# Sink attention with scores from stacked high and low parts, one key projection, and VectorE's probabilities behind the next pair's scores

**Profile.** One profiled execution on the slowest core, in us unless ns is written; L12 is line 12 of the kernel. 1 busy time (PEld: TensorE's weight loads), 2 busy tenths in 40 slices (PEclk: granted clock), 3 DMA queues, 4 the chain that ended last, 5 costly groups with the idle time before them and its releaser, 6 DMA issues.

```text
span 2023.4 us, 24604 instructions
## 1 busy us (share of the span) xinstructions
PE 1963.8 (97%) x9830; PEld 1645.7 (81%) x9830; DVE 1372.6 (68%) x1954; ACT 828.8 (41%) x1307; POOL 231.7 (11%) x234
## 2 busy tenths in 40 slices
PE   8999999999999999999999999999999999999997
PEld 6888887788888888888888888778888878888786
DVE  5477766997798667756754874555555567787774
ACT  5233334542233345544332443444344444544442
POOL 2133221003211320010000001100000101001011
PEclk9999999999999999999999999999999989999998
DMA  5211123336444431123444332311111323332331
GB/s 183 74 58 62 53 63 103 132 129 220 166 151 146 151 110 42 32 79 140 156 146 141 139 115 94 104 63 42 42 34 40 116 75 122 94 136 80 139 94 53
DMA packets 60963, 208.40 MB, mean 103 GB/s; under 512 B 6832, under 2 KB 7152, under 8 KB 59696
## 3 DMA queue, kind: packets, MB, share of 16 engines
q1 hardware_dynamic: 53296, 193.19, 28.6%
q10 hardware_dynamic: 7552, 13.64, 1.9%
HBM read 196.31 MB, written 10.49 MB: 102 GB/s over the span
## 4 chain that ended last, share of the span: by engine, by line
PE 79%; DVE 12%; ACT 5%; issue 3%; POOL 1%; DMA 0%; ACTq 0%; DVEq 0%; SPq 0%
PE PS L324 20%; PE PS L328 20%; PE PS L327 20%; PE PS L436 3%; DVE wlo L1881 2%; PE PS L935 2%; PE PS L331 1%; PE PS L334 1%; PE PS L335 1%; ACT whi L1198 1%; PE PS L924 1%; PE PS L687 1%; PE PS L728 1%; DVE col_f L2102 1%; PE PS L544 1%
## 5 line engine op out<-in xcount | busy, mean ns | idle before, releaser
L324 PE MATMUL PS<-nhi,whi 128*128 128x512 f32 x1456 | 589.6, 405 | 15.5 <-DVE wlo L1881 3.4
L328 PE MATMUL PS<-nhi,wlo 128*128 128x512 f32 x1456 | 571.3, 392 | 0.0
L327 PE MATMUL PS<-nlo,whi 128*128 128x512 f32 x1456 | 570.4, 392 | 0.0
L1881 DVE TENSOR_TENSOR wlo<-raw,whi 128x1024 fp32r<-128x1024 f32 x291 | 368.5, 1276 | 176.2 <-ACT whi L1198 175.1
L1198 ACT ACTIVATE whi<-raw 128x1024 fp32r<-128x1024 f32 x291 | 303.5, 1053 | 207.4 <-PE PS L324 132.9
L324 PEld LDWEIGHTS PS<-nhi,whi 128*128 128x128 f32 x1456 | 275.9, 189 | 77.6 <-issue 9.7
L328 PEld LDWEIGHTS PS<-nhi,wlo 128*128 128x128 f32 x1456 | 275.1, 189 | 59.7
L327 PEld LDWEIGHTS PS<-nlo,whi 128*128 128x128 f32 x1456 | 275.9, 190 | 51.9 <-issue 1.0
L2731 POOL TENSOR_TENSOR diag<-diag,sqb 128x512 f32<-128x512 f32 (+1 forms) x56 | 73.6, 1314 | 778.2 <-ACT sqb L1207 695.7
L324 PE MATMUL PS<-hh_f,whi 128*128 128x512 f32 x352 | 137.2, 390 | 0.0
L328 PE MATMUL PS<-hh_f,wlo 128*128 128x512 f32 x352 | 137.0, 389 | 0.0
(11 more groups left out here) (358 smaller groups left out, 3366.7 us busy)
## 6 DMA issues: line engine op xcount, KB each, us to landing
raw<-in_stream SPq DMA_DIRECT2D x291, 512.0 KB, 3.5
aw_f<-in_ada SPq DMA_DIRECT2D x48, 512.0 KB, 4.4
rows<-sd_f ACTq DMA_DIRECT2D x32, 256.0 KB, 2.3
rows_h<-rows SPq DMA_DIRECT2D x8, 1024.0 KB, 6.1
wd_f<-in_decay ACTq DMA_DIRECT2D x16, 256.0 KB, 3.0
hT<-in_xT SPq DMA_DIRECT2D x8, 256.0 KB, 7.5
out<-hT SPq DMA_DIRECT2D x8, 256.0 KB, 2.0
wd_f<-in_filt_out ACTq DMA_DIRECT2D x8, 128.0 KB, 3.1
```

The costliest lines, as they stand in the source:

```text
L324: op = e.matmul(out, hi, xh, start=first, stop=False)
L327: e.matmul(out, hi, xl, start=False, stop=False)
L328: return e.matmul(out, lo, xh, start=False, stop=last)
L1881: e.tensor_tensor(m.wlo[:, c % HL, :], m.raw[:, c % RAW, :], m.whi[:, c % HL, :].bitcast(F), SUB).then_inc(*s.w_lo.tick(c))
```

**Old kernel.**

| | us |
|---|---|
| time, median of 3 runs (2024.80 to 2028.76) | 2025.62 |
| the profiled execution's own time | 2025.27 |
| its span | 2023.4 |
| TensorE matmul (PE) busy | 1963.8 (97%) |
| TensorE weight load (PEld) busy | 1645.7 (81%) |
| VectorE (DVE) busy | 1372.6 (68%) |
| ScalarE (ACT) busy | 828.8 (41%) |
| GpSimd (POOL) busy | 231.7 (11%) |
| chain that ended last, share of PE | 79% |
| the same, share of DVE / ACT | 12% / 5% |

**Reference program.**

```python
def swa_sink_attention(x, k, v, w_q, sinks, w_o):
    b_, s_, _ = x.shape
    nb = s_ // WINDOW
    q = (x @ w_q).reshape(b_, nb, WINDOW, ATT_KV_HEADS, ATT_GROUP, ATT_HEAD_DIM)
    ...
    kb, vb = band(k), band(v)
    scores = jnp.einsum('bnqkgd,bnskd->bnkgqs', q.astype(F32), kb.astype(F32)) * ATT_HEAD_DIM ** -0.5
    ...
    scores = scores - slopes[:, :, None, None] * dist.astype(F32)
    scores = jnp.where(valid[None, :, None, None], scores, -jnp.inf)
    ...
    m = jnp.maximum(jnp.max(scores, axis=-1, keepdims=True), sink)
    e = jnp.exp(scores - m)
    probs = e / (jnp.sum(e, axis=-1, keepdims=True) + jnp.exp(sink - m))
    out = jnp.einsum('bnkgqs,bnskd->bnqkgd', probs, vb.astype(F32))
    return out.reshape(b_, s_, ATT_Q_HEADS * ATT_HEAD_DIM).astype(x.dtype) @ w_o
```

**Patch.** The keys are projected once, both heads side by side, scaled into `kt`, and split into a high part `kh` and a low part `kl`, each head's parts in both halves of the partitions. The queries of a pair are scaled into `qt`; `qs` holds, for each head, its high part in its own 64 partitions and its low part in the other 64. Scores are then two fp32r matmuls accumulated in PSUM: `qs` by `kh`, and `qs` by `kl`. Block 0 handles only its own 128 keys. On VectorE a pair's probabilities come behind the next pair's scores, and the order of projection tiles on TensorE is new: one chain of tiles runs three ahead, and three instead of two output tiles of the output projection are begun early. ScalarE takes a pair's four copies of transposed probabilities first and then the next pair's eight exponentials in one run, where before the two were interleaved.

```diff
...
-        a.kz = p("kz", [128, 2, 2, T + 128])
+        a.kh, a.kl = p("kh", [128, 2, T], FR), p("kl", [128, 2, T], FR)
         a.vz = p("vz", [128, 4, 2, 2, 128])
-        a.qb = p("qb", [128, 2, T])
+        a.qt = p("qt", [128, 2, T])
+        a.qs = p("qs", [128, 2, 2, T], FR)
         a.s = p("s", [128, 2, 8, 256])
         a.pt = p("pt", [128, 4, 512])
-        a.dist = p("dist", [128, 2, 256])
+        a.kt = a.pt[:, 0, :]
+        a.dist = p("dist", [128, 256])
...
-SWA_TILES = [2, 2, 2, 2, 1, 1, 1, 1, 1]
-SWA_AHEAD = [7, 0, 0, 1, 1, 1, 1, 1, 1]
+SWA_LEAD = 3
+SWA_TILES = [4, 0, 1, 0, 0, 0, 1, 2, 0]
+SWA_BEGUN = [0] * 6 + [1] * 7 + [0] + [2] * 7
+SWA_AHEAD = [KD] * 7 + [11, 10]
+head_keys = lambda blk: slice(128, 256) if blk == 0 else slice(0, 256)
...
-        for n in range(2):
-            run(project(n, "kv", n, ("kv", n), khi, klo, lambda: q.wait_ge(*s.h.at("down0", 1, 6 + n)), ready))
+        run(project(0, "kv", 0, ("kv",), khi, klo, lambda: q.wait_ge(*s.h.at("down0", 1, 6)), ready))
...
-                    q.wait_ge(*s.h.at("down0", 1, blk))
-                q.wait_ge(*s.taken_v.at("wq", i))
-                q.wait_ge(*s.taken_v.at("kz", kv, 1))
+                    q.wait_ge(*s.h.at("down0", 1, 7 if blk == 1 else blk))
+                q.wait_ge(*s.made_a.at("qh", i, 1))
+                q.wait_ge(*s.made_v.at("ql", i, 1))
+                q.wait_ge(*s.made_a.at("kh", kv, 1))
+                q.wait_ge(*s.made_v.at("kl", kv, 1))
+                ks = slice(128 * max(blk - 1, 0), 128 * blk + 128)
                 for x in range(2):
-                    op = e.matmul(B[blk][:, 256 * x:256 * x + 256], a.qb[:, z, 128 * blk:128 * blk + 128],
-                                  a.kz[:, kv, x, 128 * blk:128 * blk + 256], start=True, stop=True)
+                    out = B[blk][:, 256 * x:256 * x + 256][:, head_keys(blk)]
+                    rows = a.qs[:, z, x, 128 * blk:128 * blk + 128]
+                    e.matmul(out, rows, a.kh[:, kv, ks], start=True, stop=False)
+                    op = e.matmul(out, rows, a.kl[:, kv, ks], start=False, stop=True)
                 op.then_inc(*s.sc_mm.tick("s", i, blk))
...
-                for j in range(4):
+                for j in range(4) if blk else (1, 3):
                     q.wait_ge(*s.made_v.at("pn", i, 2 * blk + j // 2))
                     op = e.transpose(b[:, 128 * j:128 * j + 128],
...
-        begun = [out(i) for i in range(2)]
-
-        def begin(todo):
-            for i in todo:
+        begun = [out(i) for i in range(3)]
+
+        def begin():
+            for i in SWA_BEGUN:
                 next(begun[i])
                 yield

+        pr = chain(value_rows(), *[proj(i) for i in range(2, KD)], begin())
         none = iter(())
         for i in range(-1, KD):
             x = softmax(i + 1) if i + 1 < KD else none
+            y = values(i) if i >= 0 else none
             if i < 0:
-                pr = value_rows()
-            elif i + 2 < KD:
-                pr = proj(i + 2)
-            else:
-                pr = begin([0] * 6 if i == KD - 2 else [1] * 7 + [0])
-            y = values(i) if i >= 0 else none
+                for _ in range(4):
+                    next(pr)
             for _ in range(5):
                 next(x, None)
-                if i < 0:
-                    next(pr, None)
-            for n in SWA_TILES:
-                for _ in range(n):
-                    next(pr, None)
-                next(y, None)
-                next(x, None)
-            for g in (y, x, pr):
+            if i < 0:
+                for _ in range(KD - 4 + SWA_LEAD):
+                    next(pr)
+            else:
+                for n in SWA_TILES:
+                    for _ in range(n):
+                        next(pr)
+                    next(y, None)
+                    next(x, None)
+            for g in (y, x):
                 run(g)
+        run(pr)
         for i in range(KD):
-            run(begun[i] if i < 2 else out(i))
+            run(begun[i] if i < 3 else out(i))
...
-            for _ in range(5):
-                yield
             q.wait_ge(*s.made_v.at("nm", i))
-            if i > 1:
-                q.wait_ge(*s.made_v.at("pn", i - 2, 7))
             for j in range(8):
-                e.activation(sc[:, j, :], sc[:, j, :], ACT.Exp, bias=sm[:, 2, j:j + 1],
+                row = sc[:, j, head_keys(j // 2)]
+                e.activation(row, row, ACT.Exp, bias=sm[:, 2, j:j + 1],
                              accum_out=sm[:, 4, j:j + 1]).then_inc(*s.made_a.tick("ex", i, j))
-                if j % 2:
-                    yield
             q.wait_ge(*s.made_v.at("sd", i))
             e.activation(sm[:, 5, :], sm[:, 3, :], ACT.Exp).then_inc(*s.made_a.tick("es", i))
-            for _ in range(4):
-                yield
-
-        def values(i):
-
-            def turn(blk):
-                q.wait_ge(*s.turned.at("pt", i, blk))
-                if i:
-                    q.wait_ge(*s.valued.at("on", i - 1, blk))
-                e.activation(a.pt[:, blk, :], B[4 + blk % 2], ACT.Copy).then_inc(*s.made_a.tick("pt", i, blk))
-
-            turn(0)
-            yield
-            for blk in range(4):
-                if blk < 3:
-                    turn(blk + 1)
-                    yield
-                yield
+
+        def turn(i, blk):
+            q.wait_ge(*s.turned.at("pt", i, blk))
+            if i:
+                q.wait_ge(*s.valued.at("on", i - 1, blk))
+            if blk:
+                op = e.activation(a.pt[:, blk, :], B[4 + blk % 2], ACT.Copy)
+            else:
+                own = lambda x: x.rearrange("p (x k c) -> p x k c", x=2, k=2)[:, :, 1, :]
+                op = e.activation(own(a.pt[:, 0, :]), own(B[4]), ACT.Copy)
+            op.then_inc(*s.made_a.tick("pt", i, blk))
+
+        def high_o(i):
             q.wait_ge(*s.valued.at("on", i, 3))
             if i == 0:
                 q.wait_ge(*s.filled.at("kvv"))
             e.activation(a.khi[:, i, :], B[6], ACT.Copy).then_inc(*s.hid_hi.tick("on", i))
+
+        def high_q(i):
+            q.wait_ge(*s.taken_v.at("wq", i))
+            if i > 1:
+                q.wait_ge(*s.sc_mm.at("s", i - 2, 3))
+            for x in range(2):
+                ps = slice(64 * x, 64 * x + 64)
+                e.activation(a.qs[ps, i % 2, x, :], a.qt[ps, i % 2, :], ACT.Copy).then_inc(*s.made_a.tick("qh", i, x))
...
-        for n in range(2):
-            run(w.steps(KD))
-        none = iter(())
-        for i in range(-1, KD):
-            x = softmax(i + 1) if i + 1 < KD else none
-            if i < 0:
-                pr = w.steps(KD)
-            elif i + 2 < KD:
-                pr = w.steps(KD)
-            else:
-                pr = w.steps(6 if i == KD - 2 else KD)
-            y = values(i) if i >= 0 else none
-            for _ in range(5):
-                next(x, None)
-                if i < 0:
-                    next(pr, None)
-            for n in SWA_AHEAD if i >= 0 else SWA_TILES:
-                for _ in range(n):
-                    next(pr, None)
-                next(y, None)
-                next(x, None)
-            for g in (y, x, pr):
-                run(g)
-            if i < 0:
-                values_of_rows()
+        run(w.steps(KD))
+        high_q(0)
+        high_q(1)
+        for half in range(2):
+            for kv in range(2):
+                q.wait_ge(*s.taken_v.at("kv"))
+                x = kv ^ half
+                e.activation(a.kh[64 * x:64 * x + 64, kv, :], a.kt[64 * kv:64 * kv + 64, :],
+                             ACT.Copy).then_inc(*s.made_a.tick("kh", kv, half))
+        run(w.steps(SWA_AHEAD[0]))
+        softmax(0)
+        values_of_rows()
         for i in range(KD):
-            run(w.steps(1 if i < 2 else KD))
+            if i:
+                high_o(i - 1)
+            run(w.steps(SWA_AHEAD[i + 1]))
+            for blk in range(4):
+                turn(i, blk)
+            if i + 2 < KD:
+                high_q(i + 2)
+            if i + 1 < KD:
+                softmax(i + 1)
+        high_o(KD - 1)
+        for i in range(KD):
+            run(w.steps(1 if i < 3 else KD))
...
-            e.tensor_tensor(a.qb[:, i % 2, :], B[b], m.rb2[:, :], MUL).then_inc(*s.taken_v.tick("wq", i))
-
-        def proj(i):
-            yield from w.steps(KD)
-            take_q(i, 7)
-
-        def softmax(i):
-            z = i % 2
-            sc, sm = a.s[:, z], a.sm[:, z]
+            e.tensor_tensor(a.qt[:, i % 2, :], B[b], m.rb2[:, :], MUL).then_inc(*s.taken_v.tick("wq", i))
+
+        def low_q(i, x):
+            z, ps, po = i % 2, slice(64 * x, 64 * x + 64), slice(64 - 64 * x, 128 - 64 * x)
+            q.wait_ge(*s.made_a.at("qh", i, x))
+            e.tensor_tensor(a.qs[po, z, x, :], a.qt[ps, z, :], a.qs[ps, z, x, :].bitcast(F),
+                            SUB).then_inc(*s.made_v.tick("ql", i, x))
+
+        def scores(i):
+            sc = a.s[:, i % 2]
```

(170 more changed lines are left out.)

**Outcome.**

| | before | after |
|---|---|---|
| time, median | 2025.21 us (4 runs, 2023.90 to 2028.76) | 2001.41 us (4 runs, 2000.39 to 2006.37) |
| profiled execution's own time | 2025.27 us | 2006.37 us |
| its span | 2023.4 us | 2004.5 us |

What follows compares the result with a forecast made beforehand. The prediction took TensorE to bound the kernel; scores 13, key projection 5.5, transposes 2 and filled idle time 2 summed to 22.5 us saved, giving 2003 us, 8 times in 10 between 1998 and 2010.

Steps and rivals of the forecast that it cites:

- Scores: 3.46 us a pair become about 1.8, 13 us in all.: TensorE, attention pairs: 16 fp32 passes of 0.216 us become 16 stacked matmuls, saving 1.7 us a pair, 13 over eight pairs.
- The guess that had no row: TensorE, scores: a 256-column matmul typed like the weights was taken at the 0.11 us profiled for 128 columns.
- The second key projection: 5.5 us.: TensorE, key projection: dropping 24 matmuls of 0.23 us each saves 5.5 us.
- Sixteen transposes: 2 us.: TensorE, attention pairs: sixteen dropped transposes save 2 us.
- Idle TensorE time: 2 us, by the third output tile begun early.: TensorE, first scores to output projection: idle 3.6 us; the third output projection begun early fills about 2 of it.
- TensorE busy 42.43 of 42.49 us over three pairs: Attention pairs before the change: read as TensorE bounding the kernel, with VectorE busy only 31.37 us.
- The new limit: TensorE at 12.3 us a pair, VectorE close behind at 11.3.: Attention pairs after the change: TensorE still leads at 12.3 us a pair, against VectorE's about 11.3 plus handovers.
- Scores ahead of probabilities hide the exponentials.: Attention pairs: the next pair's scores ahead of this pair's probabilities hide eight exponentials, 4.0 us a pair.
- The way to be slower, in-order queues in line at 15.3 us a pair: Attention pairs: VectorE's 11.3 us waits for ScalarE's 4.0 us of exponentials each pair; 2039 us; chance of slower 0.04.
- It should last to the end.: Stages behind the attention: they are as much TensorE's, so the 22.5 us saved should last to the kernel's end.

**Why the prediction was right.**

The forecast was 2003 us, 22.5 us less, and the kernel took 2001.41 us, 23.8 less. **The main cause of the gain is work taken off TensorE, which paces the attention before and after: 12.5 + 5.5 + 1.8 = 19.8 of the 22.3 us by which the attention stage got shorter (176.80 to 154.47 us).** With copies of that work put back into the changed kernel, and nothing else undone, the stage took 176.10 us and the kernel 2024.19 us, 0.9989 of the kernel before. The rest of the gain is TensorE's waits: those for ScalarE's copies of the transposed probabilities, 4.1 us before, are gone.

- *Scores: 3.46 us a pair become about 1.8, 13 us in all.* They became 1.90 us: 8 x 1.56 = 12.5 us. The guess that had no row, that a 256-column matmul of this type costs no more than the 0.11 us of a 128-column one, was nearly right: 0.12 us. Making the scores one fp32 matmul again, two passes of 0.216 us, lengthened the stage by 7.9 us, though the product with the keys' low parts was left out.
- The Trainium skill, page "FP8 and Floating Point Precision", section "TensorE Precision Notes", counts four passes through the array for a true fp32 product. The trace agrees in size: 256 columns hold TensorE 0.43 us in fp32 and 0.12 us in fp32r, a factor of 3.6. In records it shows two matmuls for each fp32 one.
- *The second key projection: 5.5 us.* The key matmuls ran 737.10 to 748.00 us before and 737.93 to 743.38 after, 10.9 and 5.45 us: 5.5 us.
- *Sixteen transposes: 2 us.* At 0.11 us each, 1.8 us, of which the new wait for the first probabilities takes back about 1.0.
- *Idle TensorE time: 2 us, by the third output tile begun early.* Idle time in the stage fell by 3.56 - 1.74 = 1.8 us, but the size was right by luck, for this step named the wrong wait. 2.0 us of the idle time before were waits for ScalarE's copies of the transposed probabilities, which stood behind exponentials in its queue; with the copies ahead of the exponentials they went to nothing. The one the third tile stands against, for the low part of the finished outputs, was 1.4 us before and 1.6 after; with that tile undone it was 3.0, and the stage took 1.3 us more. So the tile only kept a new wait away.
- *TensorE busy 42.43 of 42.49 us over three pairs* was read in the prediction as no wait at all. Overlapping records hid one: eight products held TensorE 1.16 us behind a late copy and hold 0.89 now. TensorE's weight loads waited 4.1 us for copies, 2.0 of them visible as idle matmul time, so 2.1 us more were won that the sum did not have. The account then is 19.8 + 1.8 + 2.1 - 1.0 = 22.7 us against 22.3 measured. That the copies' new place in ScalarE's queue did this is read from the trace; no run undid it alone.
- *The new limit: TensorE at 12.3 us a pair, VectorE close behind at 11.3.* Measured 12.26 and 11.29 us. The margin was read rightly and is thin: in five of the eight pairs TensorE already waits 0.2 us for the first probabilities, so of the 8 x 1.14 = 9.1 us that scores in fp32 cost only 7.9 showed.
- *Scores ahead of probabilities hide the exponentials.* VectorE did not wait for them in the steady pairs; with that order undone (a pair's probabilities ahead of the next pair's scores) it waited 1.11 us a pair, the pair took 12.48 us, and the stage 162.00 us. So this order keeps 7.5 us from being lost, 6.4 of them in the last two pairs, where TensorE has only tiles that wait for VectorE: 3.4 us are longer waits and 3.0 the clock, granted at 0.51 behind a wait of 3.07 us.
- *The way to be slower, in-order queues in line at 15.3 us a pair*, did not come about even with the old order: 12.48 us. It had added all exponentials to VectorE's work, while VectorE's subtractions for the next queries and weights (2.6 us) overlap them.
- *It should last to the end.* 22.3 us in the stage and 23.8 by the medians agree within the interval (0.21% is 4 us). In the profiled executions 3.4 us of it are missing: the stage starts 0.8 us later after the change, and what lies behind it takes 2.6 us longer. Behind it the granted clock was lower (0.93 against 0.97 and 0.97 against 1.00 in two like stretches of 50 us, which is 2.0 and 1.5 us of full clock), and the runs of one kernel spread with the clock: after the change 2000.39 us at a mean of 0.991 and 2006.37 at 0.988.

**What to carry to other kernels.**

Where one engine is busy for nearly the whole of a repeated stretch and the next one has room, the starts of neighbouring pieces in the chain give the price of each operation, and removed operations times price is the gain, until the next engine's load is reached; add that load up first. An fp32 matmul with zeros for half its rows can be replaced by fp32r matmuls with high and low parts stacked in those rows. A busy share near 100% does not say that the engine never waits: compare the price of the same group of instructions from place to place in the chain, and look at the waits of the weight load too. When work is reordered, look at the last repeats separately: there the filling work runs out or depends on the slow chain.

**What the runs showed of the hardware.**

- A 128x128 by 256-column fp32r matmul in a stream of others, each with its own weight load, starts every 0.12 us; with 128 columns every 0.11 us; with 512 columns every 0.23 us. An fp32 matmul of 256 columns runs as two passes of 0.216 us (16 passes in 3.46 us), so two fp32r matmuls of it cost 0.24 us against one fp32 matmul's 0.43.
- After one TensorE wait of 3.07 us the granted clock was 0.51 for 5.92 us, which cost about as much again as the wait. Waits of 1.15, 1.41 and 1.87 us in these runs were followed by full clock. The Trainium skill, page "TensorE: Matmul & The Clock Gate", section "What's actually happening", states that this clock runs at one of two rates, half or full; the rows with 0.51 and 1.00 agree.
